# First block: gate rows turned and spread by turning a column, gate copies at the head of a step, value tiles evicted later

### Which function is being tuned?

```python
proj = h @ w_in[l]
dq, dk, dvv, mq, mk, mv, mo, mi, mf = jnp.split(proj, IN_OFFSETS, axis=-1)
o_diff = diff_attention(dq, dk, dvv, lam)
...
i_pre = (mi + b_igate[l]).astype(jnp.float32).transpose(0, 2, 1)
logf = jax.nn.log_sigmoid((mf + b_fgate[l]).astype(jnp.float32)).transpose(0, 2, 1)
hm = mlstm_chunkwise(to_heads(mq, MLSTM_QK_DIM), to_heads(mk, MLSTM_QK_DIM),
                     to_heads(mv, MLSTM_V_DIM), i_pre, logf)
# in a chunk: b = cumsum(logf); logD = b[:, None] - b[None, :] + i[None, :], causal
# m_comb = max(b + m, max(logD)); scores = (q k^T) * exp(logD - m_comb)
# h = num / max(|den|, exp(-m_comb))
o_mlstm = hm.reshape(B, S, MLSTM_WIDTH) * jax.nn.sigmoid(mo)
mixed = jnp.concatenate([o_diff, o_mlstm], axis=-1) @ w_out[l]
```

### What does the change do?

Rows 5, 6 and 7 of the gates are all turned at step 4 (six small transposes instead of four). ScalarE copies them to `atok` at the head of its step 5, ahead of the attention copies and exponentials. The maximum of a head is spread over the partitions by turning a column of `atok`, read 128 times over with a broadcast, with two 128x128 transposes into bank 2, in place of the selector matmul; the selector table leaves the constants. The two evictions of `mv` move within ScalarE's step 6 from its head to behind the exponentials. TensorE waits for the gate copies ahead of the first spread.

```diff
--- before.py
+++ after.py
@@ -105,10 +105,6 @@
         both = rope(500000.0, ROT, tokens).transpose(0, 2, 1, 3)
         cos, sin = both[:, :, 0], both[:, :, 1]
         c[name] = np.stack([cos, cos, sin, -sin], 2)
-    sel = np.zeros((P, NH1, P))
-    for h in range(NH1):
-        sel[h, h, :] = 1
-    c["sel"] = sel
     c["rotated"] = (np.arange(P) % HD < ROT).astype(np.float32)[:, None]
     return c
 
@@ -352,7 +348,7 @@
         rows = sb("rows", [P, sum(n for _, n in at_row.values())])
         small = sb("small", [P, 256])
         gt_in = sb("gt_in", [P, KT * 8])
-        atok = sb("atok", [P, 2, TOK, 4])
+        atok = sb("atok", [P, 3, TOK, 4])
         tabs = sb("tabs", [P, 8, TOK, 2, ROT])
         gq = sb("gq", [P, 8])
 
@@ -931,7 +927,6 @@
             S_ = st["mix"]
             units = list(units_diff())
             n = len(units)
-            sel = const("sel", "p (h c) -> p h c", dict(h=NH1))
             for u in range(MIX_STEPS):
                 if u == 0:
                     for nm in ("qt0", "qt1", "kt0", "kt1"):
@@ -951,7 +946,7 @@
                 if u == GATE_STEP:
                     pe.wait_ge(s["gates"], at(st["in1"], "gates", 5))
                     pe.wait_ge(*is_free(S_, "gate_m"))
-                    for j, r in enumerate((5, 7)):
+                    for j, r in enumerate((5, 6, 7)):
                         for t in range(TOK):
                             last = pe.transpose(ps[:, 0, (j * 2 + t) * 4:(j * 2 + t) * 4 + 4],
                                                 gm[0:4, r, t * P:(t + 1) * P], ident[0:4, 0:4])
@@ -984,8 +979,12 @@
                             pe.wait_ge(*is_drained(S_, nm))
                         pe.wait_ge(s["mqk"], at(st["in1"], "mqk", 2))
                     pe.wait_ge(*is_free(S_, f"m{h}"))
-                    pe.matmul(ps[:, 2, 0:S], sel[0:4, h, :], gm[0:4, 6, :], start=True, stop=True)\
-                        .then_inc(full[2], 1)
+                    if h == 0:
+                        pe.wait_ge(*is_drained(S_, "gate_m"))
+                    for t in range(TOK):
+                        last = pe.transpose(ps[:, 2, t * P:(t + 1) * P],
+                                            atok[:, 1, t, h:h + 1].broadcast_to([P, P]), ident)
+                    last.then_inc(full[2], 1)
                     r0 = (h % 2) * HD
                     pe.wait_ge(*is_free(S_, f"ls{h}"))
                     kk, qq = mqkT[r0:r0 + HD, 2 + h // 2, :], mqkT[r0:r0 + HD, h // 2, :]
@@ -1382,10 +1381,12 @@
             for u in range(MIX_STEPS):
                 if u < TOK:
                     evac_v(IN1, f"dv{u}", 0, vv[:, u, 0:512], stat("rstd", 2)[:, u:u + 1])
-                if u == HEAD_STEP - 1:
-                    for t in range(TOK):
-                        evac_v(S_, f"mv{t}", 0, vm(t)[:, :, 0:VD], stat("rstd", 2)[:, t:t + 1],
-                               ps[:, 2 + t, :].rearrange("p (h c) -> p h c", h=NH1))
+                if u == GATE_STEP + 1:
+                    act.wait_ge(*is_full(S_, "gate_m"))
+                    act.activation(atok[:, 0:2, :, :], ps[:, 0, 0:16].rearrange("p (r t h) -> p r t h", r=2, t=2),
+                                   ACT.Copy)
+                    act.activation(atok[:, 2, :, :], ps[:, 0, 16:24].rearrange("p (t h) -> p t h", t=2), ACT.Exp,
+                                   scale=-1.0).then_inc(drained[0], 1)
                 if 4 <= u < n + 4:
                     v = u - 4
                     un = units[v]
@@ -1411,6 +1412,10 @@
                                               bias=stat(f"nmax{u % 2}", 2)[:, g:g + 1],
                                               accum_out=den_of(units[u], u, g))
                     last.then_inc(s["prob"], 1)
+                if u == HEAD_STEP - 1:
+                    for t in range(TOK):
+                        evac_v(S_, f"mv{t}", 0, vm(t)[:, :, 0:VD], stat("rstd", 2)[:, t:t + 1],
+                               ps[:, 2 + t, :].rearrange("p (h c) -> p h c", h=NH1))
                 if u < 2:
                     split(IN1, 14 + u)
                 h = u - HEAD_STEP - 1
@@ -1423,11 +1428,6 @@
                         last = act.activation(wmat[:, h % 2, c:c + W], lsm(h)[:, c:c + W], ACT.Exp, scale=-1.0,
                                               bias=atok[:, 0, t, h:h + 1])
                     last.then_inc(s["wm"], 1)
-                if u == GATE_STEP + 1:
-                    act.wait_ge(*is_full(S_, "gate_m"))
-                    act.activation(atok[:, 0, :, :], ps[:, 0, 0:8].rearrange("p (t h) -> p t h", t=2), ACT.Copy)
-                    act.activation(atok[:, 1, :, :], ps[:, 0, 8:16].rearrange("p (t h) -> p t h", t=2), ACT.Exp,
-                                   scale=-1.0).then_inc(drained[0], 1)
                 for q in range(7):
                     if u == MIX_SPLIT[q]:
                         split(S_, q)
@@ -2015,7 +2015,7 @@
                 den = ps[:, LO_BANKS[g], :].rearrange("p (t c) -> p t c", t=2)[:, :, VD:VD + 1]
                 nd = stat(f"nd{g % 2}", 2).rearrange("p (t c) -> p t c", t=2)
                 dm = stat("sum_a", 16).rearrange("p (t h) -> p t h", t=TOK)[:, :, 4 + g:5 + g]
-                em = atok[:, 1, :, g:g + 1]
+                em = atok[:, 2, :, g:g + 1]
                 link(dve.scalar_tensor_tensor(out=nd, in0=den, scalar=-1.0, in1=em, op0=ALU.mult, op1=ALU.max))
                 dve.tensor_tensor(dm, den, nd, ALU.max).then_inc(s["dm"], 1)
```

### Where does the old version spend its time?

How to read it: one execution, slowest core, us unless ns; L and a number is a source line. 1 busy time by engine, 2 the same in 40 slices (tenths; PEclk the granted TensorE clock), 3 DMA queues, 4 the chain that set the end, 5 groups by cost and what they waited for, 6 DMA issues and landing times.

```text
span 1102.6 us, 19200 instructions
## 1 busy us (share of the span) xinstructions
PE 1088.1 (99%) x7052; PEld 950.0 (86%) x7052; DVE 774.9 (70%) x1405; ACT 642.0 (58%) x1112; POOL 23.0 (2%) x55
## 2 busy tenths in 40 slices
PE   9999999999999999999999999999999999999998
PEld 8967798999878887888888999999877779999997
DVE  5876655555567667666755977877876748877876
ACT  5476655445465656566566555555666656555553
POOL 0000000000000000100010000000001010000000
PEclk9999999999999999999999999999999999999999
DMA  8643446656646554365524565565552425656562
GB/s 320 188 134 96 153 143 203 189 189 181 189 123 205 180 175 131 97 191 186 169 67 153 170 194 190 172 199 193 163 188 84 146 97 171 194 188 194 174 203 96
DMA packets 117038, 184.15 MB, mean 167 GB/s; under 512 B 6640, under 2 KB 70384, under 8 KB 116720
## 3 DMA queue, kind: packets, MB, share of 16 engines
q1 hardware_dynamic: 116688, 183.03, 52.3%
q10 hardware_dynamic: 288, 0.29, 0.1%
HBM read 182.25 MB, written 1.05 MB: 166 GB/s over the span
## 4 chain that ended last, share of the span: by engine, by line
PE 86%; DVE 6%; ACT 5%; issue 1%; DMA 1%; SPq 0%; DVEq 0%; ACTq 0%
PE ps L673 11%; PE ps L675 10%; PE ps L674 10%; PE ps L697 9%; PE ps L699 9%; PE ps L698 9%; PE ps L756 5%; PE ps L757 5%; PE ps L758 5%; DVE w_lo L1766 3%; PE ps L847 2%; PE ps L870 2%; ACT w_hi L1184 2%; PE ps L890 1%; DVE hid L2262 1%; PE ps L819 1%
## 5 line engine op out<-in xcount | busy, mean ns | idle before, releaser
L1766 DVE TENSOR_TENSOR w_lo<-w_stage,w_hi 128x1024 fp32r<-128x1024 f32 x336 | 403.7, 1222 | 180.9 <-ACT w_hi L1184 179.9
L1184 ACT ACTIVATE w_hi<-w_stage 128x1024 fp32r<-128x1024 f32 x336 | 349.6, 1054 | 185.1 <-PE ps L675 89.4
L697 PE MATMUL ps<-aT_hi,w_hi 128*128 128x256 f32 x992 | 281.5, 284 | 1.4 <-DVE aT_lo L1780 1.0
L699 PE MATMUL ps<-aT_hi,w_lo 128*128 128x256 f32 x992 | 280.7, 283 | 0.0
L698 PE MATMUL ps<-aT_lo,w_hi 128*128 128x256 f32 x992 | 280.7, 283 | 0.0
L673 PE MATMUL ps<-w_hi,aT_hi 128*128 128x512 f32 x480 | 192.2, 400 | 3.7 <-issue 1.2
L697 PEld LDWEIGHTS ps<-aT_hi,w_hi 128*128 128x128 f32 x992 | 190.2, 192 | 3.3 <-issue 1.3
L698 PEld LDWEIGHTS ps<-aT_lo,w_hi 128*128 128x128 f32 x992 | 190.3, 192 | 1.0
L699 PEld LDWEIGHTS ps<-aT_hi,w_lo 128*128 128x128 f32 x992 | 190.2, 192 | 0.0
L675 PE MATMUL ps<-w_hi,aT_lo 128*128 128x512 f32 x480 | 187.4, 390 | 0.0
L674 PE MATMUL ps<-w_lo,aT_hi 128*128 128x512 f32 x480 | 187.0, 390 | 0.0
(11 more groups left out here) (241 smaller groups left out, 1126.2 us busy)
## 6 DMA issues: line engine op xcount, KB each, us to landing
w_stage<-in_ffn_w_up SPq DMA_DIRECT2D x88, 512.0 KB, 4.6
w_stage<-in_a_w_qkv SPq DMA_DIRECT2D x72, 512.0 KB, 4.1
w_stage<-in_ffn_w_down SPq DMA_DIRECT2D x44, 512.0 KB, 3.3
w_stage<-in_w_up SPq DMA_DIRECT2D x32, 512.0 KB, 4.0
w_stage<-in_w_down SPq DMA_DIRECT2D x32, 512.0 KB, 4.2
w_stage<-in_w_in SPq DMA_DIRECT2D x24, 512.0 KB, 4.7
w_stage<-in_b_w_qkv SPq DMA_DIRECT2D x24, 512.0 KB, 4.5
w_stage<-in_w_out SPq DMA_DIRECT2D x8, 512.0 KB, 3.8
```

The lines of the kernel that those rows point to most:

```text
L697: pe.matmul(o, wh, aT_hi[:, k, :], start=(k == 0), stop=False)
L699: last = pe.matmul(o, wl, aT_hi[:, k, :], start=False, stop=(k == KT - 1))
L1184: act.activation(w_hi[:, slot, :], w_in[:, slot, :], ACT.Copy).then_inc(hi_done[slot], 1)
L1766: dve.tensor_tensor(w_lo[:, slot, :], w_in[:, slot, :], w_hi[:, slot, :].bitcast(F32), ALU.subtract).then_inc(lo_done[slot], 1)
```

### How fast was the old version?

| | before |
|---|---|
| median of 3 runs | 1104.12 us |
| profiled execution, own time | 1104.38 us |
| its span | 1102.6 us |
| TensorE matmul busy | 1088.1 us (99%) |
| VectorE busy | 774.9 us (70%) |
| ScalarE busy | 642.0 us (58%) |
| granted TensorE clock, mean | 1.0 |
| chain that ended last | PE 86%, DVE 6%, ACT 5% |

### Faster or slower?

New time over old: 0.998, so close to no change.

| | before | after |
|---|---|---|
| median of 20 runs each | 1104.3 us | 1102.7 us |
| lowest and highest | 1103.91 and 1106.04 us | 1101.32 and 1103.24 us |
| ratio, with 95% interval | | 0.998 (0.9973 to 0.9986) |
| profiled execution, own time | 1104.38 us | 1102.16 us |
| its span and mean granted clock | 1102.6 us, 1.0 | 1100.4 us, 0.998 |

By this ratio the change gains 0.2%; the medians lie 1.6 us (0.14%) apart. The 20 times of after fall into two groups by the mean clock that TensorE was granted: 7 executions with a mean of 1.0, median 1101.64 us, and 13 with a mean of 0.998, median 1102.86 us. The profiled one is of the second group, so both the gain and what it lost again are in its trace.

A forecast was written before the change was run, and what follows sets the result against it. The prediction took TensorE as the bound between about 74 and 98 us, with two holes made by ScalarE. It summed 1.15 + 1.6 - 0.1 = 2.65 us, kept 2.5, and forecast 1101.6 us, range 1100.7 to 1102.8.

The forecast's parts named there:

- sum for the mixer: Between about 74 and 98 us, in the first block: 1.15 + 1.6 - 0.1 = 2.65 us saved.
- TensorE's two holes behind ScalarE's gate copies and its copy of an attention output: Interleaved attention steps of the first block: waits of 1.02 and 0.46 us; 1.15 us of 1.48 counted as gain.
- The spread of the gate maxima by transposes: First block: two transposes (0.22 us) replace a 0.62 us matmul, four times; saves 0.40 us a head, 1.6 in all.
- the first hole: Matmul opening bank 0 for the output gate stands 1.02 us until the second gate copy; earlier gate copies remove it.
- the second hole: A step later, a value product stands 0.46 us until an attention output is copied, behind two value evictions (1.26 us).
- VectorE taking the bound over: At the spreads: VectorE waits 3.6 and 3.4 us over two heads each, so it follows and doesn't become the bound.
- The smaller constants: At the kernel's start: the constants shrink, but TensorE doesn't wait for them after its start; no gain counted.
- The way to a slower kernel: First block: late value evictions and gate copies delay the first spread, each step slips; 1105.5 us; slower given 0.03.
- What follows ... begins earlier by as much: Closing VectorE and ScalarE chain, then MLP: begins earlier by the 2.65 us, less a little for VectorE's work; 2.5 kept.

### Why was the prediction right on the mixer and 1.1 us off in the time?

The prediction was 1101.6 us, from 1100.7 to 1102.8; measured were 1102.7 us, 1.6 us below the kernel before. Its sum for the mixer held; the step from there to the end of the kernel did not. That the time still lies in the range, 0.1 us from its upper end, is luck: nothing in the forecast allowed for the clock.

- **Main cause of the gain.** TensorE was the bound in the mixer, and the change takes 2.78 us out of its path: the distance from the kernel's first matmul to the first of the output projection fell from 98.43 to 95.65 us, and the traces of three more runs repeat these two distances within 0.05 us. The forecast sum was 2.65.
- **TensorE's two holes behind ScalarE's gate copies and its copy of an attention output, put at 1.15 us: 1.28 us.** With ScalarE's order changed alone the same distance was 97.15 us and the time 1103.0 us. The matmul that waited 1.02 us for the gate copies waits for nothing any more, and the value product's wait fell from 0.46 to 0.22 us. The forecast let part of the first hole pass into a wait for VectorE's probabilities; these were in time. What is left lies in the second hole instead, where the copy still stands behind a weight split of 1.04 us; that the two errors nearly cancel is luck.
- **The spread of the gate maxima by transposes, put at 1.6 us less 0.1 for two more gate transposes: 1.44 us.** With this alone, and ScalarE's order as before, the distance was 96.99 us. Two transposes of a column read 128 times over take 0.31 us up to the next product in place of 0.62 for the selector product in two passes, and they start 0.22 us behind the value product ahead of them instead of 0.32. The 0.41 us a head are the forecast's 0.40, though the forecast took them all from the matmuls' own durations. The Trainium skill, "TensorE: Matmul & The Clock Gate", section "Terms", calls the transpose mode 4 times faster for FP32. The traces here show about 2 times, against a plain product: 16 plain products of the identity, 128 columns each and two passes each, take 3.73 us, 0.23 each; a transpose of 128 columns takes 0.11.
- **VectorE taking the bound over, ruled out: it didn't.** Over two heads each it still waits 2.0 and 2.5 us for the spread, where it waited 3.6 and 3.4.
- **The smaller constants, left out of the sum: rightly.** With the unused selector table put back among the constants the executions at full clock took 1101.52 to 1101.62 us, as without it.
- **The way to a slower kernel** was that the late value evictions would hold up the first spread. They end 0.9 us ahead of it.
- **The step that failed: "What follows ... begins earlier by as much".** The forecast moved the rest of the kernel up as a block and put the clock at nothing. It begins earlier, but 13 of 20 executions have a lower mean clock (0.998), and the one of them that was profiled comes to the MLP at half clock. Over 134 to 138 us the granted clock was 0.57, where the profile before has 1.0; the MLP's first 15 matmuls ran at half speed, 1.2 GHz, and 1.18 us of the gain were gone. At full clock the changed kernel takes 1101.64 us, the time forecast, and the kernel before 1104.25 to 1104.31; at the lower clock the changed kernel takes 1102.86. Its median, 1102.7, lies in the lower group because that is the larger one; that of the kernel before lies among its executions at full clock. Filling the two holes in front of the MLP (0.58 and 1.05 us) with plain products gave 1101.47 us and no execution of six at 0.998. The kernel before has executions at 0.998 as well, 9 of 23 in one comparison and 4 of 15 in another, and none of 11 with its holes filled.

The granted clock ahead of the MLP was 1.0 in the profiled execution of the kernel before and 0.57 over 4 us in that of the changed kernel, with the same plain products, holes and transposes ahead; within the changed kernel alone, 7 executions have a mean of 1.0 and 13 of 0.998. The Trainium skill, "TensorE: Matmul & The Clock Gate", section "What's actually happening", has the gate pass all pulses or half of them by how busy TensorE has lately been, and calls the number of slow matmuls variable from run to run. The traces agree with both: half clock is the lower level seen, and the same code meets it in some executions only.

What stays open is why one kernel meets the fall more often than another, and how far it does: 13 of 20 for the changed kernel and 2 of 6 for it with the table kept; 9 of 23 and 4 of 15 for the kernel before; 3 of 10 with the spread alone; 0 of 10 with the order alone. With shares that scatter this much in one and the same code, it is not shown that the change itself raised the share. The kernels differ in when the holes come, by up to 3.4 us, and in little else there; that the moment decides it was not tried. Nor do the runs tell whether it is the idle time that brings the clock down or the plain products put into it that keep it up, since filling changes both.

### What carries over to other kernels?

A sum of holes and durations on the bounding engine, taken from one stretch of the timeline, was good to 0.15 us here; both parts of the change were worth what their rows said. What failed is the tacit step that all that follows only moves. With the clock at 1.0 it did: 2.6 to 2.7 us of the 2.78 arrive at the end. Look along the whole rest of the kernel for stretches where TensorE waits and transposes and does little else, look at the granted clock behind them in every execution and not only in the profiled one, and fill such holes with products that end when the wait does.

### What did the runs show of the hardware that was not expected?

The clock fell to half behind holes of only 0.58 and 1.05 us, with 1.32 us of transposes between, in some executions and not in others with the same instructions ahead of the MLP. In two profiled executions it fell at different places: at the MLP's first matmul in one, about three matmuls later in the other. With four products of the identity in the second hole (1.06 us) and two more ahead of the first, none of 17 executions of two kernels had 0.998 (one had a mean of 0.999, at no cost in time). A weight load stands idle 0.33 us behind a selector product over 4 partitions and 0.17 us behind two transposes. Of the 0.41 us a head that the spread by transposes saves between the products around it, 0.10 lie in its earlier start. The first matmul of the kernel starts anywhere from 11.10 to 11.69 us in seven traces, which is enough to hide or feign a gain of this size in two single profiles.
